# Alternating long and short attention units in a decoder step, one unit deeper

## What was changed

The first half of a new list of units runs through the tiles 7, 6, 5, 4 (long), the other through 0, 1, 2, 3 (short), and units of the two alternate. The pipeline is one unit deeper: transposes of unit a-3, values of unit a-4. There are four probability buffers, two of 1024 and two of 512 numbers, which take the place of three of 1024. At each step ScalarE copies the transposes before it does the exponential, not after. The statistics of the compressed branch have two buffers. The places of units and heads are looked up in the new list.

```diff
-AHEAD = 2
+AHEAD = 3
 NPM = AHEAD + 1
...
+def tile_units(i):
+
+    out = [(i, 0, 0, 0, 4 * (i + 1))]
+    for h in range(NH):
+        out.append((i, h, 1, 0, P * (i + 1)))
+        k0 = max(0, i - 4) * P
+        out.append((i, h, 2, k0, P * (i + 1) - k0))
+    return out
+
 def attention_units():
 
-    out = []
-    for i in range(NT):
-        out.append((i, 0, 0, 0, 4 * (i + 1)))
-        for h in range(NH):
-            out.append((i, h, 1, 0, P * (i + 1)))
-            k0 = max(0, i - 4) * P
-            out.append((i, h, 2, k0, P * (i + 1) - k0))
-    return out
+    long = [u for i in range(NT - 1, NT // 2 - 1, -1) for u in tile_units(i)]
+    short = [u for i in range(NT // 2) for u in tile_units(i)]
+    return [unit for pair in zip(long, short) for unit in pair]
+
+
+def unit_places():
+
+    units = {u[0:3]: a for a, u in enumerate(attention_units())}
+    heads = [u[0:2] for u in attention_units() if u[2] == 1]
+    compressed = [u[0] for u in attention_units() if u[2] == 0]
+    return units, heads, compressed
...
-        cst = sb("cst", [P, 3, NH])
+        cst_ = sb("cst", [P, 2, 3, NH])
...
-        Pm = at(38176, NPM, T)
+        Pm = [at(38176, T), at(40224, T // 2), at(39200, T), at(40736, T // 2)]
...
             for a in range(n_at + AHEAD + 1):
                 if a < n_at:
                     i, h, br, _, nk = AT[a]
-                    if br == 1 and i * NH + h + 2 < NT * NH:
-                        queries_hi(i * NH + h + 2)
-                if a < n_at and br == 0:
-                    act.wait_ge(c_raw, i + 1)
-                    f(Pm[:, a % NPM, 0:NH * nk], Pm[:, a % NPM, 0:NH * nk], ACT.Exp, scale=SC).then_inc(exp_ready, 1)
-                elif a < n_at:
-
-                    r = a % 8 + (40 if br == 2 and i >= 4 else 0)
-                    read_out(act, ("SC", a))
-                    f(Pm[:, a % NPM, 0:nk], Pm[:, a % NPM, 0:nk], ACT.Exp, bias=st[:, r:r + 1], scale=-1.0,
-                      accum_out=st[:, 16 + a % 8:17 + a % 8]).then_inc(exp_ready, 1)
+                    if br == 1 and HEADS.index((i, h)) + 2 < NT * NH:
+                        queries_hi(HEADS.index((i, h)) + 2)
                 t = a - AHEAD
                 if 0 <= t < n_at:
-                    key, nk = ("TR", t), AT[t][4]
+                    key, keys = ("TR", t), AT[t][4]
                     full(act, key)
                     if t >= 2:
                         full(act, ("PV", t - 2))
-                    rows, w = (nk, NH * P) if AT[t][2] == 0 else (P, nk)
+                    rows, w = (keys, NH * P) if AT[t][2] == 0 else (P, keys)
                     free(f(PT[0:rows, t % 2, 0:w], slot(key)[0:rows, 0:w]), key)
+                if a < n_at and br == 0:
+                    act.wait_ge(c_raw, COMPRESSED.index(i) + 1)
+                    f(Pm[a % NPM][:, 0:NH * nk], Pm[a % NPM][:, 0:NH * nk], ACT.Exp, scale=SC).then_inc(exp_ready, 1)
+                elif a < n_at:
+
+                    r = a % 8 + (40 if br == 2 and i >= 4 else 0)
+                    read_out(act, ("SC", a))
+                    f(Pm[a % NPM][:, 0:nk], Pm[a % NPM][:, 0:nk], ACT.Exp, bias=st[:, r:r + 1], scale=-1.0,
+                      accum_out=st[:, 16 + a % 8:17 + a % 8]).then_inc(exp_ready, 1)
```

More of the change, by code:

```diff
@@ L131 @@
 KV_AT = {4: 1, 8: 2, 13: 3, 18: 5, 22: 6, 26: 7}
-def unit_number(i, h, br):
-    return i * (2 * NH + 1) + (2 * h + br if br else 0)
 LAG = 3
@@ L251, in hymba_step @@
     AT = attention_units()
+    PLACE, HEADS, COMPRESSED = unit_places()
     ctx = ExitStack()
@@ L1023, in _ @@
                             pe.wait_ge(k_lo, 1)
-                        u = i * NH + h
+                        u = HEADS.index((i, h))
                         if br == 1:
@@ L1039, in _ @@
                             c = (h % 2 * 4 + h // 2) * nk
-                            ins = tr(s[0:nk, h * P:(h + 1) * P], Pm[:, t % NPM, c:c + nk])
+                            ins = tr(s[0:nk, h * P:(h + 1) * P], Pm[t % NPM][:, c:c + nk])
                     else:
                         for c in range(0, nk, P):
-                            ins = tr(s[:, c:c + P], Pm[:, t % NPM, c:c + P])
+                            ins = tr(s[:, c:c + P], Pm[t % NPM][:, c:c + P])
                     ins.then_inc(filled, 1)
@@ L1820, in queries_hi @@
             def queries_hi(u):
-                i, h = u // NH, u % NH
+                i, h = HEADS[u]
                 lo = 64 * (h % 2)
                 if u >= QS:
-                    full(act, ("SC", unit_number((u - QS) // NH, (u - QS) % NH, 2)))
+                    full(act, ("SC", PLACE[HEADS[u - QS] + (2,)]))
                 f(qS[lo:lo + 64, u % QS], qT[lo:lo + 64, h // 2, i * P:(i + 1) * P]).then_inc(q_hi, 1)
@@ L1832, in _ @@
                     i, h, br, _, nk = AT[a]
-                    if br == 1 and i * NH + h + 2 < NT * NH:
-                        queries_hi(i * NH + h + 2)
+                    if br == 1 and HEADS.index((i, h)) + 2 < NT * NH:
+                        queries_hi(HEADS.index((i, h)) + 2)
+                t = a - AHEAD
+                if 0 <= t < n_at:
+                    key, keys = ("TR", t), AT[t][4]
+                    full(act, key)
+                    if t >= 2:
+                        full(act, ("PV", t - 2))
+                    rows, w = (keys, NH * P) if AT[t][2] == 0 else (P, keys)
+                    free(f(PT[0:rows, t % 2, 0:w], slot(key)[0:rows, 0:w]), key)
                 if a < n_at and br == 0:
-                    act.wait_ge(c_raw, i + 1)
-                    f(Pm[:, a % NPM, 0:NH * nk], Pm[:, a % NPM, 0:NH * nk], ACT.Exp, scale=SC).then_inc(exp_ready, 1)
+                    act.wait_ge(c_raw, COMPRESSED.index(i) + 1)
+                    f(Pm[a % NPM][:, 0:NH * nk], Pm[a % NPM][:, 0:NH * nk], ACT.Exp, scale=SC).then_inc(exp_ready, 1)
                 elif a < n_at:
@@ L1841, in _ @@
                     read_out(act, ("SC", a))
-                    f(Pm[:, a % NPM, 0:nk], Pm[:, a % NPM, 0:nk], ACT.Exp, bias=st[:, r:r + 1], scale=-1.0,
+                    f(Pm[a % NPM][:, 0:nk], Pm[a % NPM][:, 0:nk], ACT.Exp, bias=st[:, r:r + 1], scale=-1.0,
                       accum_out=st[:, 16 + a % 8:17 + a % 8]).then_inc(exp_ready, 1)
-                t = a - AHEAD
-                if 0 <= t < n_at:
-                    key, nk = ("TR", t), AT[t][4]
-                    full(act, key)
-                    if t >= 2:
-                        full(act, ("PV", t - 2))
-                    rows, w = (nk, NH * P) if AT[t][2] == 0 else (P, nk)
-                    free(f(PT[0:rows, t % 2, 0:w], slot(key)[0:rows, 0:w]), key)
                 for key in BETWEEN.get(a, []):
@@ L2556, in _ @@
                     i, h, br = AT[a][0:3]
-                    if br == 1 and i * NH + h + 2 < NT * NH:
-                        queries_lo(i * NH + h + 2)
+                    if br == 1 and HEADS.index((i, h)) + 2 < NT * NH:
+                        queries_lo(HEADS.index((i, h)) + 2)
                 t = a - AHEAD - 1
@@ L2564, in _ @@
                     if br == 0:
-                        own.then(v.tensor_reduce(cst[:, 1], Pm[:, (t + 1) % NPM, 0:NH * nk]
+                        cst = cst_[:, (t + 1) % 2]
+                        own.then(v.tensor_reduce(cst[:, 1], Pm[(t + 1) % NPM][:, 0:NH * nk]
                                                  .rearrange("p (h n) -> p h n", n=nk), X, ALU.add))
@@ L2583, in _ @@
                     if br == 0:
-                        pm = Pm[:, a % NPM, 0:NH * nk].rearrange("p (h n) -> p h n", n=nk)
+                        pm = Pm[a % NPM][:, 0:NH * nk].rearrange("p (h n) -> p h n", n=nk)
                         for odd in range(2):
@@ L2592, in _ @@
                         read_out(dve, key)
+                        cst = cst_[:, a % 2]
                         own.then(v.tensor_reduce(cst[:, 0], pm, X, ALU.max))
@@ L2598, in _ @@
                         if br == 2 and i >= 4:
-                            own.then(v.tensor_tensor_reduce(out=Pm[:, a % NPM, 0:P], in0=s[:, 0:P], in1=far[:, h],
+                            own.then(v.tensor_tensor_reduce(out=Pm[a % NPM][:, 0:P], in0=s[:, 0:P], in1=far[:, h],
                                                             scale=-SC, scalar=start, op0=ALU.add, op1=ALU.min,
@@ L2602, in _ @@
                             start, done, bias = mx, P, bias[:, P:]
-                        free(v.tensor_tensor_reduce(out=Pm[:, a % NPM, done:nk], in0=s[:, done:nk], in1=bias, scale=-SC,
+                        free(v.tensor_tensor_reduce(out=Pm[a % NPM][:, done:nk], in0=s[:, done:nk], in1=bias, scale=-SC,
                                                     scalar=start, op0=ALU.add, op1=ALU.min,
@@ L2627, in _ @@
                                 slot(key)[:, 0:NH * HD].rearrange("p (h d) -> p h d", h=NH),
-                                bcast(cst[:, 2], [P, NH, HD])), key)
+                                bcast(cst_[:, t % 2, 2], [P, NH, HD])), key)
                     else:
```

(2 more changed lines are left out.)

## The program it belongs to

```python
def masked_softmax(s, mask, axis): ...          # rows without a visible key give zeros

def cmp_attention(q, blocks, qpos, table):
    s = jnp.einsum('bsgrd,bcgd->bsgrc', q, blocks[:, :, 0]) * SCALE + bias
    p = masked_softmax(s, (dist >= 0)[:, None, None, :], -1)
    return jnp.einsum('bsgrc,bcgd->bsgrd', p, blocks[:, :, 1]), p

def window_prompt(q, kvw, table):
    s = jnp.einsum('bnqgrd,bnkgd->bngrqk', qb, kb[:, :, :, 0]) * SCALE + bias
    p = masked_softmax(s, mask[None, :, None, None], -1)
    return jnp.einsum('bngrqk,bnkgd->bnqgrd', p, kb[:, :, :, 1])

def combine_branches(gates, o_c, o_s, o_w):
    o = gates[..., 0:1] * o_c + gates[..., 1:2] * o_s + gates[..., 2:3] * o_w
    return o.reshape(o.shape[0], o.shape[1], NSA_WIDTH)
```

## Baseline

| | |
|---|---|
| median of 3 runs | 2109.36 us (2107.52 to 2112.32) |
| profiled execution, its own time | 2111.43 us |
| its span in the profile | 2109.6 us |
| TensorE busy (share of the span) | 1905.9 us (90%) |
| VectorE busy | 961.8 us (46%) |
| ScalarE busy | 646.3 us (31%) |
| GpSimd busy | 142.6 us (7%) |
| mean granted TensorE clock | 0.947 |
| attention units | 420 to 864 us |

### Profiler output for the unedited kernel

How to read it: one execution, slowest core, us unless ns; L and a number is a source line. 1 busy time by engine, 2 the same in 40 slices (tenths; PEclk the granted TensorE clock), 3 DMA queues, 4 the chain that set the end, 5 groups by cost and what they waited for, 6 DMA issues and landing times. The chain is left out here.

```text
span 2109.6 us, 29362 instructions
## 1 busy us (share of the span) xinstructions
PE 1905.9 (90%) x11796; PEld 1666.1 (79%) x11796; DVE 961.8 (46%) x2328; ACT 646.3 (31%) x1262; POOL 142.6 (7%) x211
## 2 busy tenths in 40 slices
PE   6699899677899998877989799899999999999996
PEld 4486556476788887745976667899999999999996
DVE  6936981456777655533240636323232323232325
ACT  4022212623444564553251337111111111111122
POOL 2000110301111000220000400000000000000000
PEclk9899999868999998988989999999999999999997
DMA  6050030423433000972311301111111111111102
GB/s 171 21 172 6 30 105 11 133 100 130 130 121 111 21 2 1 231 180 70 131 54 67 112 19 46 36 51 58 33 58 33 58 43 48 43 48 51 48 16 81
DMA packets 126845, 151.77 MB, mean 72 GB/s; under 512 B 12896, under 2 KB 110352, under 8 KB 120536
## 3 DMA queue, kind: packets, MB, share of 16 engines
q1 hardware_dynamic: 110648, 72.33, 11.7%
q0 software_dynamic: 14336, 72.24, 11.2%
q10 hardware_dynamic: 1728, 5.34, 0.7%
HBM read 141.75 MB, written 12.32 MB: 73 GB/s over the span
## 5 line engine op out<-in xcount | busy, mean ns | idle before, releaser
L762 PE MATMUL PS<-A 128*128 128x64 f32 (+13 forms) x3568 | 639.9, 348 | 35.8 <-issue 16.9
L762 PEld LDWEIGHTS PS<-A 128*128 128x128 f32 (+4 forms) x3568 | 463.2, 183 | 197.5 <-issue 82.3
L1630 ACT ACTIVATE A<-PS 128x256 f32<-128x256 f32 (+18 forms) x397 | 210.6, 545 | 358.5 <-PE PS L762 326.1
L766 PE MATMUL PS<-ident,A 128*128 128x128 f32 (+6 forms) x1466 | 222.5, 294 | 87.0 <-ACT A L1630 30.0
L766 PEld LDWEIGHTS PS<-ident,A 128*128 128x128 f32 (+6 forms) x1466 | 177.2, 147 | 121.3 <-issue 23.8
L2164 DVE TENSOR_TENSOR A<-A 128x16 f32<-128x16 f32 (+14 forms) x288 | 215.5, 756 | 121.3 <-ACTq L1975 58.5
L762 PE MATMUL PS<-hH,wL 128*128 128x384 f32 (+1 forms) x1056 | 226.4, 320 | 1.2 <-DVE hL L2164 1.2
L762 PE MATMUL PS<-hH,wH 128*128 128x384 f32 (+1 forms) x1056 | 226.0, 319 | 0.0
L762 PE MATMUL PS<-hL,wH 128*128 128x384 f32 (+1 forms) x1056 | 225.7, 319 | 0.0
L1630 ACT ACTIVATE A<-A,st 128x640 f32<-128x640 f32 (+9 forms) x149 | 116.8, 784 | 218.0 <-DVE st L2603 215.5
L2164 DVE TENSOR_TENSOR wL<-wRaw,wH 128x1024 fp32r<-128x1024 f32 (+2 forms) x76 | 82.2, 1082 | 205.2 <-ACT wH L1630 205.0
(11 more groups left out here) (283 smaller groups left out, 1919.5 us busy)
## 6 DMA issues: line engine op xcount, KB each, us to landing
wRaw<-in_ffn_wi SPq DMA_DIRECT2D x44, 512.0 KB, 3.8
wRaw<-in_ffn_wo SPq DMA_DIRECT2D x28, 384.0 KB, 3.0
A<-in_cache_mem_kv POOLq DMA_DIRECT2D x16, 512.0 KB, 4.2
A<-in_x_prompt SPq DMA_DIRECT2D x8, 512.0 KB, 7.3
A<-in_w_in SPq DMA_DIRECT2D x8, 512.0 KB, 10.1
A<-in_xkv SPq DMA_DIRECT2D x8, 512.0 KB, 4.1
A<-bias_by_distance POOLq DMA_DIRECT2D x8, 512.0 KB, 4.3
A<-out SPq DMA_DIRECT2D x16, 256.0 KB, 4.8
```

What stands on the lines that cost most here:

```text
L762: return nc.tensor.matmul(out, lhsT=lhsT, rhs=rhs, start=start, stop=stop, skip_group_check=True)
L766: return nc.tensor.transpose(out, in_, ident[b:b + n, b:b + n])
L1630: return a_.activation(out, in_, func, **kw)
```

## Timing with the edit

Change in run time: -0.88%.

The changed kernel takes 2092.78 us (median of 6 runs, 2088.09 to 2097.85), the kernel before 2109.99 us (6 runs): a ratio of 0.9912, with a 95% interval of 0.989 to 0.9934. That is about 17 us less, where 41 were forecast. The profiled execution took 2089.98 us, with a span of 2088.2 us.

The account below looks back on a forecast made before the run. TensorE was taken as the busiest engine in attention, from 420 to 864 us. Saving 49 us at the front less about 8 us taken back leaves 41 us, all on the path: 2068 us, between 2046 and 2096.

Parts of the forecast that it names:

- The direction: Whole kernel: the change makes it faster, chance 0.88, against 0.05 for the same and 0.07 for slower.
- the term of 49 us: Short tiles at the front, 420 to 580 us: spreading short units among long ones cuts 160 us to 111, saving 49.
- the forecast rate: Front work was to run as from 580 to 680 us before: TensorE 94% busy at a granted clock of 0.98.
- The second failed step: Attention after 580 us: little to win, as the last long tiles already run near TensorE's limit.
- The term of 8 us to give back: Attention: about 8 us taken back for transposes waiting on score reads in four PSUM slots and long reductions not fully covered.
- the cover that was forecast: Attention stage: with short units spread among long ones, a cache line always lies beside about a unit's mean work.
- The rival to the slower side: Whole attention stage: alternation spreads poor cover, TensorE 77% busy, 468 us instead of 444, kernel 2133 us; chance of slower 0.07.

## Looking back

### Why the prediction was right in sign and wrong in size

The forecast was 2068 us, 41 less than before, from 49 us won in the short tiles at the front less 8 us given back. The time fell by 17 us, to 2092.78 (ratio 0.9912, interval 0.989 to 0.9934). The direction held, and so did the range of 2046 to 2096 us, but by luck: the size failed, and the gain came from a part of the change that had no term in the sum.

**The main cause.** The gain comes from one part of the change: ScalarE copies finished transposes before it does the exponential of a newer unit. With that part alone, in the old order and two units ahead, the kernel took 2092.44 us (0.9888, 0.9856 to 0.992), the whole gain. With everything but that part it took 2112.82 us (0.9998, 0.9977 to 1.002), no gain. In the kernel before, a finished transpose stood behind an exponential that itself waited for VectorE: one that ended at 681.43 us was copied at 683.18. TensorE's waits for ScalarE were 17.9 us before, and 0.9 us with the copies first alone. The waits don't account for all of it: with that part alone the attention stage ended 21.7 us earlier, while TensorE's idle time in it fell by 10.3 us, from 50.3 to 40.0. The other half lies in time that reads as busy, and how it was saved there stays open.

**The step that failed first** was the term of 49 us: that spreading short units among long ones lets each cache line lie beside enough work, so that the work of the front takes 111 us instead of 160. The front did get denser (85.83 us busy of the first 100 instead of 76.93, the clock 0.88 instead of 0.71), and that came with the order: with the copies first alone it stayed at 75.37 us and 0.70, and with the new order beside them, still two units ahead, it was 84.44 us and 0.96. But it got denser by less than half of the forecast. An estimate by busy time times clock: the first 160 us held 123 us of full-clock work instead of 102, where the forecast rate would have put 147 there. And the next 211 us lost part of it, 188 instead of 197 (from 580 to 680 us TensorE was busy 88.72 instead of 93.67 us). The 32 lines lay 9.5 us apart before and after, and TensorE's wait for their weighing went from 22.8 to 27.0 us. Over the whole stage TensorE idled 41.3 us after the change and 40.0 us with the copies first alone: next to that, order and depth moved idle time from the front to the middle and took none away. The clock won in front was lost in the last stretch of the stage, from 791 us on, where it was 0.76 instead of 0.91.

Alone, the new order made the kernel slower, by 37 us in the medians (2150.65 us, 1.0154, 1.0098 to 1.021): with the copy behind the exponential, waits for ScalarE grew from 17.9 to 48.0 us, since the copy then also stood behind the reduction of a long unit. With the third unit ahead this loss was gone (0.9998 without copies first), so order and depth together came to nothing there. With the copies first and two units ahead, the new order took 2083.66 us (0.9861, 0.9818 to 0.9904) against 2092.44 us in the old one (0.9888, 0.9856 to 0.992): less in the median, at a better clock in the stage (0.95 against 0.89), but not clear of the intervals.

**The second failed step** was that after 580 us there was little to win, because TensorE was busy 105.49 of 111 us at full clock. With the copies first alone it was busy 110.57 of the same 111 us and did 912 matmuls instead of 850; from the last cache line to the end of the stage it took 138.1 us instead of 151.9. Those 13.8 us are two thirds of the 21.7 us by which the stage ended earlier with that part alone, in the tiles that were said to be near their limit.

**What was seen and not priced.** That TensorE needn't wait for an exponential to have an earlier copy was said in half a sentence, without a term. ScalarE's 215.5 us of idle time in front of exponentials, waiting for VectorE, stood in the profile's waits; what mattered was that copies that could run stood behind it. The Trainium skill, PSUM — Partial Sum Buffer, section Engine vs sequencer instructions, says that ScalarE's queue is strictly first in, first out; the trace agrees, as the copy that was ready at 681.43 us ran behind the exponential that began at 682.24.

**The term of 8 us to give back** named the right thing, transposes that wait until VectorE has read the scores, but in this change it was 3.6 us against 2.2 us before. It showed when the weighing was cut in two: 14.9 us.

**What else held the changed kernel back.** With each weighing in two halves a unit apart, the changed kernel took 2068.63 us (0.9794, 0.9756 to 0.9832), and the wait for the weighing fell from 27.0 to 3.6 us. So the weighing as one operation of 2.28 us on VectorE had held it; whether by its length or by its late start wasn't separated, since the first half also begins a unit earlier. In the old order, with copies first and two units ahead, the same cut gave 2085.82 us (0.9878, 0.9837 to 0.992), hardly less than without it. So the alternating, deeper kernel seems to have the cover that was forecast, once the weighing no longer comes in one piece. Of the 25.4 us by which the change ended the stage earlier, 4 us were lost behind it: the span shrank by 21.4 us, and TensorE waited 3.9 us for the gated unit's weights, which it had not before.

**The rival to the slower side**, poor cover over the whole stage and 2133 us, didn't come about in the full change; the order alone came out beyond it, at 2150.65 us.

Open: whether the third unit ahead costs time once the copies are first, as the change took 2092.78 us with it and 2083.66 us without it, with intervals that meet; the old order at three units ahead wasn't run. Whether the order or the depth lets the cut weighing pay, and how much of that gain is the clock and how much the waits, wasn't separated either. Nor was it tested what the low clock at the end of the stage costs.

### What to carry to other kernels

On an engine that works in order, put what is ready ahead of what still waits for another engine: two blocks exchanged in a loop gave the whole gain here, and the reordering and the deeper pipeline together gave nothing on top. Price each part of a compound change by the wait that it removes, and read whose wait the profile names before crediting the part that looks largest. And when short and long work is mixed to cover a wait, look for the longest single operation of the engine waited for: cutting one of 2.28 us in two, with the first half a unit earlier, took 24 us off the mixed and deeper kernel, and hardly anything clear of noise off the old order.

### What the hardware showed that was not expected

A TensorE that reads 95% busy at full clock had room: 850 matmuls and 98.63 us of weight loads in 111 us before, 912 and 105.23 us with the copies first, 7% more work for 5% more busy time. The Trainium skill, Perfetto Trace Analysis, section Identifying the Most-Contended Engine, says that matmul busy time is no good measure of the distance to the limit, and names the share of weight loads as one of two better ones; the trace agrees, since weight loads rose by 6.7%, nearly as the 7.3% of matmuls (the two windows don't hold quite the same units).

The granted clock of TensorE, a mix of its two levels in each of these stretches but the one at 1.00, was lower late in the changed stage: from 680 to 791 us it was 1.00 before and 0.95 after, and from 791 us to the end of the attention stage 0.91 before and 0.76 after, so that part of the clock won in the short tiles was lost again near the end. What brought it down there no run shows.
